# Two token parts in one 512-column matmul in the FFNs of a two-block transformer kernel

### What does this kernel compute?

```python
def swiglu(h, w_in, w_out):
    gate, up = jnp.split(h @ w_in, 2, axis=-1)
    return (jax.nn.silu(gate) * up) @ w_out
...
def swiglu_ffn(h, w_gate, w_up, w_down):
    return (jax.nn.silu(h @ w_gate) * (h @ w_up)) @ w_down
...
# first block, after each FFN:
        h_lat = layer_norm(DEEPNORM_ALPHA * h_lat + mod_lat[5] * f_lat, ln2_g[i], ln2_b[i])
# second block, after each FFN:
        x = x + 0.5 * rmsnorm(h, g[1])
```

### What does the change do?

The two matmuls with the high weights become one whose moving operand is the high and the low tokens side by side, 512 columns. Their products land in the two halves of a bank, and the third matmul adds to the first half. The halves are summed when they are read: ScalarE copies the second half to memory, VectorE adds the first half from the bank. For a pair, both banks are copied and added in one instruction each; then follow Silu, product and split, from memory. For the down blocks the copy is ScalarE's too, ahead of the addition to the residual (layer norm) or in place of the plain copy (RMS norm). Several semaphores of the recurrent section are merged, and a scratch size of the DMA is set.

```diff
-                mm(o, r(wh), r(x[:, 0, :]), first, False)
-                mm(o, r(wh), r(x[:, 1, :]), False, False)
-                return mm(o, r(wl), r(x[:, 0, :]), False, last)
+                mm(o, r(wh), r(x.rearrange("p a t -> p (a t)")), first, False)
+                return mm(o[:, 0:SEQ], r(wl), r(x[:, 0, :]), False, last)
...
-                                last = mm3(bank[:, 2 * q + g, 0:SEQ], wh[:, k, cols], wl[:, k, cols], u_parts[:, k], k == 0, k == DC - 1)
+                                last = mm3(bank[:, 2 * q + g, :], wh[:, k, cols], wl[:, k, cols], u_parts[:, k], k == 0, k == DC - 1)
...
-                            last = mm3(bank[:, m, 0:SEQ], wh[:, j, :], wl[:, j, :], hidden[:, k], k == 0, k == FC - 1)
+                            last = mm3(bank[:, m, :], wh[:, j, :], wl[:, j, :], hidden[:, k], k == 0, k == FC - 1)
...
+            def down_halves(batch, over, squares=False):
+                for m in range(DC + 1):
+                    if m < DC:
+                        over(act, m)
+                        copy(sq2[:, m, :], bank[:, m, SEQ:2 * SEQ]).then_inc(s["down_half"], 1)
+                    if squares and m:
+                        act.wait_ge(s["yb_ready"], DC * batch + m)
+                        act.activation(sq2[:, m - 1, :], yb[:, m - 1, :], ACT.Square).then_inc(s["sq_ready"], 1)
...
-                    act.activation(silu_g[:, q, :], bank[:, 2 * q, 0:SEQ], ACT.Silu).then_inc(s["silu_ready"], 1)
+                    copy(halves[:, q], bank[:, 2 * q:2 * q + 2, SEQ:2 * SEQ]).then_inc(s["half_ready"], 1)
+
+                    def silu():
+                        act.wait_ge(s["pair_free"], FC * f + i + 1 + 3)
+                        act.activation(silu_g[:, q, :], halves[:, q, 0, :], ACT.Silu).then_inc(s["silu_ready"], 1)
+
+                    def hidden_hi():
+                        act.wait_ge(s["whole_done"], FC * f + i + 1)
+                        act.activation(r(hidden[:, i, 0, :]), whole[:, q, :], ACT.Copy).then_inc(s["hid_hi"], 1)
+
                     if last:
-                        act.wait_ge(s["pair_free"], FC * f + i + 1 + 3)
-                        act.activation(r(hidden[:, i, 0, :]), whole[:, q, :], ACT.Copy).then_inc(s["hid_hi"], 1)
+                        silu()
+                        hidden_hi()
                         split_hi(*ahead, layer)
                         return
-
-                    split_hi(*ahead, layer, lambda: act.wait_ge(s["pair_free"], FC * f + i + 1 + 3))
-                    act.activation(r(hidden[:, i, 0, :]), whole[:, q, :], ACT.Copy).then_inc(s["hid_hi"], 1)
+                    split_hi(*ahead, layer, silu)
+                    hidden_hi()
...
+                    if down is not None:
+                        dve.wait_ge(s["down_half"], DC * down + m + 1)
+                        dve.tensor_tensor(sq2[:, m, :], bank[:, m, 0:SEQ], sq2[:, m, :], ALU.add)
+                        dve.drain()
+                        x = h[:, m, cols]
+                        seg = cols.start // SEQ
+                        dve.scalar_tensor_tensor(x, sq2[:, m, :], mod[:, row * DC + m, seg:seg + 1], x, ALU.mult, ALU.add).then_inc(s["r_ready"], 1)
+                        continue
...
-                    dve.wait_ge(s["silu_ready"], FC * f + i + 1)
+                    dve.wait_ge(s["half_ready"], FC * f + i + 1)
                     dve.wait_ge(s["lo_ready"], PARTS * f + i + 2)
-                    dve.tensor_tensor(whole[:, q, :], silu_g[:, q, :], bank[:, 2 * q + 1, 0:SEQ], ALU.mult).then_inc(s["pair_free"], 1)
+                    dve.tensor_tensor(halves[:, q], bank[:, 2 * q:2 * q + 2, 0:SEQ], halves[:, q], ALU.add).then_inc(s["pair_free"], 1)
                     if not last:
                         split_lo(f, *ahead)
+                    dve.wait_ge(s["silu_ready"], FC * f + i + 1)
+                    dve.tensor_tensor(whole[:, q, :], silu_g[:, q, :], halves[:, q, 1, :], ALU.mult).then_inc(s["whole_done"], 1)
...
+                    if down is not None:
+                        dve.wait_ge(s["down_half"], DC * down + m + 1)
+                        dve.tensor_tensor(yb[:, m, :], bank[:, m, 0:SEQ], sq2[:, m, :], ALU.add).then_inc(s["yb_ready"], 1)
+                        continue
```

More of the change, by code:

```diff
@@ L208, in build @@
         gated = sb("gated", [P, 2, 3, SEQ])
+        halves = sb("halves", [P, 3, 2, SEQ])
         with nc.sbuf_tensor("tokens", [P, DC, SEQ], F32) as tokens:
@@ L365, in build @@
         panel_done = [sem(f"panel_done{s}") for s in range(SLOTS)]
-        names = """cond_ready mod_ready u_ready mla_done mla_copied lat_copied lat_squared lat_ssq lat_std latn_ready mod_copied rows_turned hi_ready lo_ready hid_hi hid_ready whole_ready uhi_ready krope_ready
+        names = """cond_ready mod_ready u_ready mla_done mla_copied lat_copied lat_squared lat_ssq lat_std latn_ready mod_copied rows_turned hi_ready lo_ready half_ready whole_done down_half hid_hi hid_ready whole_ready uhi_ready krope_ready
             qr_ready s_done max_ready exp_done p_ready pt_done
@@ L371, in build @@
             parts_split parts_lo odd_lo
-            proj_done cin_ready conv_done act_ready kq_sq kq_ssq kq_std kq_ready z_ready vt_done vt_ready kt_done
-            kt_ready kk_done kk_ready kqm_ready oacc_sq oacc_ssq oacc_std y_ready
+            proj_done cin_ready conv_done act_ready head_sq head_ssq head_std kq_ready z_ready vt_done vt_ready kt_done
+            kt_ready kk_done kk_ready kqm_ready y_ready
             yb_ready sq_ready ssq_done std_ready x_ready layer_done
@@ L690, in gdn_group @@
             def gdn_group(g):
-                pe.wait_ge(s["oacc_std"], 2 * g + 2)
+                pe.wait_ge(s["head_std"], 5 * g + 2)
                 pe.wait_ge(s["gcum_ready"], 1)
@@ L723, in gdn_group @@
                         for i, b in [[(0, 1), (1, 2)], [(2, 0)]][j]:
-                            pe.wait_ge(s["kq_sq"], 3 * g + i + 1)
-                            mm(bank[:, b, :], ones, gdn_sq[:, i, :], True, True).then_inc(s["kq_ssq"], 1)
+                            pe.wait_ge(s["head_sq"], 5 * g + i + 1)
+                            mm(bank[:, b, :], ones, gdn_sq[:, i, :], True, True).then_inc(s["head_ssq"], 1)
                 project(2, 0, bank[:, 7, 0:SEQ], SEQ)
                 project(2, 1, bank[:, 7, SEQ:TOK], SEQ).then_inc(s["proj_done"], 1)
-                pe.wait_ge(s["kq_std"], 3 * g + 3)
+                pe.wait_ge(s["head_std"], 5 * g + 5)
                 project(2, 2, bank[:, 0, 0:SEQ], SEQ)
@@ L860, in gdn_group @@
                 for half in range(2):
-                    pe.wait_ge(s["oacc_sq"], 2 * g + half + 1)
-                    mm(bank[:, half * 4, :], ones, gdn_sq[:, half, :], True, True).then_inc(s["oacc_ssq"], 1)
+                    pe.wait_ge(s["head_sq"], 5 * g + half + 4)
+                    mm(bank[:, half * 4, :], ones, gdn_sq[:, half, :], True, True).then_inc(s["head_ssq"], 1)
             def mean_square(i):
@@ L1103, in norm_shift, with layer_norm @@
                     act.activation(h[:, k, cols], h[:, k, cols], ACT.Identity, bias=b[:, k:k + 1]).then_inc(s["h_ready"], 1)
-            def layer_norm(n, b, cols, following=None, between=None):
+            def down_halves(batch, over, squares=False):
[6 more added lines that the diff above has]
+                        act.activation(sq2[:, m - 1, :], yb[:, m - 1, :], ACT.Square).then_inc(s["sq_ready"], 1)
+            def layer_norm(n, b, cols, following=None, between=None, over=None):
+                if over:
+                    down_halves(None, over)
                 if following:
@@ L1261, in gdn_group @@
                         for j in range(GKH):
-                            act.activation(gdn_sq[:, j, :], k_fm[:, j, :], ACT.Square).then_inc(s["kq_sq"], 1)
+                            act.activation(gdn_sq[:, j, :], k_fm[:, j, :], ACT.Square).then_inc(s["head_sq"], 1)
                     if b == 4:
                         act.drain()
-                        act.activation(gdn_sq[:, 2, :], q_fm.rearrange("p a t -> p (a t)"), ACT.Square).then_inc(s["kq_sq"], 1)
+                        act.activation(gdn_sq[:, 2, :], q_fm.rearrange("p a t -> p (a t)"), ACT.Square).then_inc(s["head_sq"], 1)
                     for j, bk in {4: [(0, 1), (1, 2)], 5: [(2, 0)]}.get(b, []):
-                        act.wait_ge(s["kq_ssq"], 3 * g + j + 1)
-                        act.activation(gdn_std[:, j, :], bank[:, bk, :], ACT.Sqrt, bias=EPS_RMS).then_inc(s["kq_std"], 1)
+                        act.wait_ge(s["head_ssq"], 5 * g + j + 1)
+                        act.activation(gdn_std[:, j, :], bank[:, bk, :], ACT.Sqrt, bias=EPS_RMS).then_inc(s["head_std"], 1)
                 silu(7)
@@ L1308, in gdn_group @@
                         act.wait_ge(sd["od_ready"], 2 * (2 * g + 2))
-                    act.activation(gdn_sq[:, half, :].rearrange("p (a t) -> p a t", a=2), o_acc[:, 2 * half:2 * half + 2, :], ACT.Square).then_inc(s["oacc_sq"], 1)
```

(48 more changed lines are left out.)

### Where does the old version spend its time?

How to read it: one execution, slowest core, us unless ns; L and a number is a source line. 1 busy time by engine, 2 the same in 40 slices (tenths; PEclk the granted TensorE clock), 3 DMA queues, 4 the chain that set the end, 5 groups by cost and what they waited for, 6 DMA issues and landing times.

```text
span 3520.0 us, 52286 instructions
## 1 busy us (share of the span) xinstructions
PE 3158.6 (90%) x20664; PEld 2683.3 (76%) x20664; DVE 1710.6 (49%) x2707; ACT 1276.6 (36%) x2131; POOL 682.0 (19%) x622
## 2 busy tenths in 40 slices
PE   8999899999889889879889899899878979987898
PEld 1435399798368768768768789899768979976898
DVE  0214354553264575675665445464455535446454
ACT  0112243443244444444444234353224425422342
POOL 0000000000046446445546200000260000016000
PEclk9999999999889989989989999999979989997899
DMA  9110244545510020010010034434213434431243
GB/s 356 48 72 1 96 149 160 206 176 190 195 72 1 1 73 1 2 72 1 24 49 1 25 125 171 185 144 163 112 72 114 159 137 173 155 125 72 96 176 111
DMA packets 29739, 375.14 MB, mean 107 GB/s; under 512 B 3184, under 2 KB 4464, under 8 KB 4592
## 3 DMA queue, kind: packets, MB, share of 16 engines
q1 hardware_dynamic: 29552, 372.53, 28.7%
HBM read 371.47 MB, written 1.05 MB: 106 GB/s over the span
## 4 chain that ended last, share of the span: by engine, by line
PE 48%; issue 33%; DVE 8%; POOL 4%; DVEq 3%; ACT 3%; POOLq 1%; DMA 0%; ACTq 0%; PEldq 0%
PE bank L470 45%; DVE arena L1788 2%; POOL arena L1524 2%; PE bank L824 2%; DVEq L1772 1%; DVE arena L1848 1%; POOLq L1523 1%; DVEq L1790 1%; ACT arena L1041 1%; POOL arena L1522 1%; DVE alibi L1873 1%; DVE arena L1786 0%; DVEq L1901 0%; POOL arena L1489 0%; ACT arena L1281 0%
## 5 line engine op out<-in xcount | busy, mean ns | idle before, releaser
L470 PE MATMUL bank<-u_parts,ffn_arena 128*128 128x256 f32 x7392 | 904.8, 286 | 29.2 <-DVE u_parts L1580 22.4
L470 PEld LDWEIGHTS bank<-u_parts,ffn_arena 128*128 128x128 f32 x7392 | 901.8, 194 | 33.8 <-DVE u_parts L1580 18.1
L1041 ACT ACTIVATE arena<-bank 128x512 f32<-128x512 f32 (+3 forms) x573 | 324.1, 583 | 743.1 <-PE bank L470 333.5
L470 PE MATMUL bank<-arena 128*128 128x128 f32 (+5 forms) x4112 | 560.7, 294 | 27.5 <-ACT arena L1041 22.7
L470 PEld LDWEIGHTS bank<-arena 128*128 128x128 f32 (+2 forms) x4112 | 499.0, 194 | 79.8 <-issue 43.2
L470 PE MATMUL bank<-ffn_arena 128*128 128x256 f32 x3696 | 449.8, 285 | 13.2 <-DVE ffn_arena L1704 13.2
L470 PEld LDWEIGHTS bank<-ffn_arena 128*128 128x128 f32 x3696 | 448.4, 194 | 14.6 <-issue 8.5
L1684 DVE TENSOR_TENSOR ffn_arena<-ring,ffn_arena 128x1024 fp32r<-128x1024 f32 x308 | 363.0, 1222 | 71.1 <-ACT ffn_arena L1136 70.3
L1489 POOL TENSOR_TENSOR arena<-arena,con 128x512 f32<-128x512 f32 x224 | 286.9, 1304 | 295.4 <-PE bank L470 193.7
L1136 ACT ACTIVATE ffn_arena<-ring 128x1024 fp32r<-128x1024 f32 x308 | 307.2, 1049 | 87.8 <-DVE h L1654 70.1
L1679 DVE TENSOR_TENSOR ffn_arena<-ring,ffn_arena 128x704 fp32r<-128x704 f32 x224 | 189.8, 889 | 223.2 <-ACT ffn_arena L1133 223.2
(11 more groups left out here) (232 smaller groups left out, 3201.2 us busy)
## 6 DMA issues: line engine op xcount, KB each, us to landing
ring<-panels SPq DMA_DIRECT2D x136, 2048.0 KB, 8.2
ring<-downs SPq DMA_DIRECT2D x56, 1408.0 KB, 6.0
h<-h_in SPq DMA_DIRECT2D x1, 2048.0 KB, 24.6
con<-consts SPq DMA_DIRECT2D x1, 1472.0 KB, 20.2
alibi<-slopes SPq DMA_DIRECT2D x1, 1024.0 KB, 8.2
out<-h SPq DMA_DIRECT2D x1, 1024.0 KB, 4.8
par<-params SPq DMA_DIRECT2D x1, 461.5 KB, 3.2
lpar<-lparams SPq DMA_DIRECT2D x2, 191.5 KB, 5.4
```

The source lines that it names most:

```text
L470: return pe.matmul(o, w, x, start=first, stop=last)
L1041: return act.activation(o, i, ACT.Copy, scale=scale)
```

### How long did it take before?

| | |
|---|---|
| median of 3 executions | 3522.06 us (3521.21 to 3522.16) |
| span of the profiled execution | 3520.0 us |
| TensorE matmul busy | 3158.6 us, 90% |
| FFN matmuls gate and up: busy, count | 904.8 us, 7392 |
| FFN matmuls down: busy, count | 449.8 us, 3696 |
| VectorE busy, ScalarE busy | 1710.6 us (49%), 1276.6 us (36%) |
| granted TensorE clock in two stretches of 40 us inside an FFN (from 2700 and 2740 us) | 1.00 |
| the same at 1230 to 1240 us, in the recurrent section | 1.00 |

### Did it help?

Faster: a run takes 0.53% less time than it did.

The kernel after took 3507.62 us (median of five, 3498.9 to 3511.14), the kernel before 3522.16 us (five, 3521.21 to 3527.86). The ratio is 0.9947 with a 95% interval of 0.9936 to 0.9958: faster by 0.5%, some 15 to 23 us; the two medians lie 14.5 us apart. The single times of after spread over 12 us, those of before over 7 us. The profiled execution of after was a short one: span 3497.1 us against 3520.0 us.

What follows compares the result with a forecast made beforehand. TensorE was taken to bound the kernel inside the seven FFNs. The terms -36 (matmul stream), +9 (wait before the down part) and +5 (end of the down part) summed to -22 us, so 3500 us, range 3488 to 3516.

Steps and rivals of the forecast that it cites:

- one matmul instruction fewer for each weight chunk: In the seven FFNs, a triple of matmuls goes from 360 to 350 ns; over 3696 triples, -36 us.
- the wait before the down part: Where TensorE waits for the last hidden chunk, 1.92 us grows by about 1.35 us; in seven FFNs +9 us.
- the end of the down part: After the last down matmul, another copy (about 0.4 us), and a further step in three layer-normed FFNs: together +5 us.
- an elementwise chain longer than TensorE's pair: In the 154 pairs, hand-offs bring the 5.3 us chain to 5.9 against 5.6 us: 3546 us; chance of slower 0.09.

### Why was the prediction right, and where it was off?

The forecast was 3500 us with a range of 3488 to 3516 us; measured were 3507.62 us, inside the range and on the faster side, as forecast. The ratio of 0.9947 is about -19 us (-15 to -23), the two medians give -14.5 us, and -22 was forecast. (10 ns for each of 3696 chunks is 37 us, which the forecast wrote as 36.)

**The main cause, rightly named: one matmul instruction fewer for each weight chunk shortens TensorE's stream.** The forecast took TensorE's stream as what bounds the FFNs. In the recurrent section of the kernel before, 24 matmuls of 512 columns take 5.53 us, 230 ns each, and in its FFNs two of 256 columns take 240 ns; 3696 weight chunks then give -36 us. With the merged matmul alone, the evictions of before and the product of high weights and low tokens left unread, the kernel took 3488.96 us against 3522.74 us, -34 us. With the merged matmul taken apart again and all new evictions kept it took 3538.47 us: the gain is gone, pairs are 5.76 us apart as before. In the kernel after itself the stream is 36 us shorter: 25.1 us in the gate and up parts, 8.8 us in twelve down halves of each FFN and 2.2 us in the last ones. At a granted clock of 1.00 (the 2.4 GHz level) the second 256 columns cost 110 ns (230 - 120), so some 10 of the 120 ns of a 256-column matmul go with the instruction, and those were won. That the mean came out so near to 10 ns is in part luck: no stretch ran at the 350 ns forecast for a weight chunk, each ran at either 347 or 353 ns.

The Trainium skill ("TensorE: Matmul & The Clock Gate", Part 1) gives back-to-back matmuls that run warm (at the 2.4 GHz level) a fixed cost of about 2.5 ns over N / 2.4 GHz; by that figure one instruction fewer would bring an estimated 2.5 ns x 3696 = 9 us, less than the 16 us that the evictions cost. This trace doesn't agree: by that formula a 256-column matmul takes 109 ns, and in the FFN stream, where each matmul has its own weight load, it takes 120 ns; the stream won 34 us.

**Rightly sized: the wait before the down part.** TensorE waits there until the last pair is evicted. The forecast was 1.35 us more in each of seven FFNs, +9 us; the timeline shows 3.31 instead of 1.92 us, and +9.7 us in all, made of the ScalarE copy (0.60 us) and the VectorE sum (0.69 us) with their hand-offs.

**Missed: the clock behind that wait.** The sum held every term at full clock. In the kernel before the granted clock fell behind the wait in three of seven FFNs, which the forecast didn't look at; in after it fell in all seven, and the first halves of the down parts (the first 11 of 22 hidden chunks of the first output block) grew by 6.5 us in all. In the kernel before, two copies that nobody reads were added to the last eviction and nothing else was changed: the wait grew to 3.1 us and more, the clock fell in six of seven FFNs and the time rose from 3522.74 to 3538.47 us. With only the last pair of each FFN in its old form, the kernel after took 3494.45 us, with the clock falling in three of seven. Counted over the profiles of six kernels, waits of 1.8 to 2.0 us came with a fall in 9 of 21 cases, always a short one (about 1.5 us lost), and waits of 3.1 to 3.5 us in 18 of 21, ten of them long (about 2.5 us lost). Why one wait lowers the clock and an equal one doesn't is not shown. The Trainium skill (the same page, Part 1) says that the activity monitor's window runs freely, and that where in it the matmuls begin decides when the clock changes. That the same wait of 1.92 us was followed by a clock of 1.00 in one FFN and of 0.77 in another agrees with it.

**Wrong by nearly as much the other way: the end of the down part.** The forecast added 5 us for the copy (and in the layer-normed FFNs a further step) behind the last down matmul. The timeline of the kernel after shows why nothing of it lies on the path in an RMS-normed FFN:

```profile
3479.72 3.62 PE L471 MATMUL bank<-u,con 128*128 128x256 f32 x16
3479.92 0.38 ACT L1041 ACTIVATE u<-bank 128x256 f32<-128x256 f32 x1 [5.09 <-PE bank L471]
...
3480.34 0.42 DVE L1961 TENSOR_TENSOR u<-bank,u 128x256 f32<-128x256 f32 x1 [5.35 <-ACT u L1041]
3480.79 0.42 ACT L1112 ACTIVATE u<-u 128x256 f32<-128x256 f32 x1 [0.18 <-DVE u L1961]
```

When the last down matmul ends, TensorE goes straight into the matmuls that sum the squares (8 in the program, 16 records in the trace), and those of the first seven blocks keep it busy while the last block is copied, summed and squared (done at 3481.2 us; TensorE's group runs on without a gap to 3483.3 us). The same group took 3.61 us in before. In a layer-normed FFN the sums of the mean do the same: they take 3.61 us in both kernels, and the last new step ends 1.6 us after they begin. The overlooked term of +6.5 us and the needless one of +5 us nearly cancel, so the total came out better than its parts.

**The rival, an elementwise chain longer than TensorE's pair, did not come true.** The forecast estimated the ScalarE and VectorE steps of one pair at about 5.3 us, and saw a loss if hand-offs made them 5.9 us. Where ScalarE is behind, the trace shows how fast the chain can go. Timeline of ScalarE in the kernel after, at the start of a turn of the loop:

```profile
3330.13 1.28 ACT L1041 ACT_TABLE_LOAD   x1
3331.43 0.60 ACT L1041 ACTIVATE halves<-bank 128x512 f32<-128x512 f32 x1
...
3332.99 1.28 ACT L1173 ACT_TABLE_LOAD   x1
3334.29 0.42 ACT L1173 ACTIVATE gated<-halves 128x256 f32<-128x256 f32 x1
...
3337.70 0.58 ACT L1041 ACTIVATE halves<-bank 128x512 f32<-128x512 f32 x1
...
3342.55 0.58 ACT L1041 ACTIVATE halves<-bank 128x512 f32<-128x512 f32 x1
```

With the two table loads (1.28 us each) evictions start 6.27 us apart (3331.43 to 3337.70), and then ScalarE catches up at 4.85 us a pair (3337.70 to 3342.55), below TensorE's 5.55. Three pairs of banks in turn take up the delay: TensorE's idle time in the gate and up parts is 29.4 us, against 29.2 us in before.

### What carries over to other kernels?

Take the size of a merge of matmuls from two forms of the same kernel that run at full clock, by the distance of their starts, not from columns: here 9 to 10 ns a chunk came true over thousands of them. Weigh against it what a longer eviction costs at the places where TensorE waits for the last one, and look there at the granted clock too; where the wait grew from 1.9 to 3.3 us the lower clock cost about two thirds of the growth once more (6.5 us on 9.7 us), and where the old kernel got a longer last eviction as much again (9.5 us on 9.2 us). Keep the short form for the last block in front of such a wait: with the last pair alone unmerged the kernel was 13 us faster than with the change throughout.

### What was not expected of the hardware?

The merged stream has two speeds, both at a granted clock of 1.00, and each stretch keeps one. The gate and up part of an FFN runs with pairs either 5.55 or 5.65 us apart (four and three of the seven in the profile of after), the down part with halves of either 3.81 or 3.88 us, independently of each other; the kernel before always showed 5.76 and 3.96 us. Groups by form over two stretches of 30 us in the kernel after (busy us, mean ns of one), the first with pairs 5.55 us apart, from 3380 us:

```profile
L471 PE MATMUL bank<-u_parts,ffn_arena 128*128 128x512 f32 x88 | 30.6, 391 | 0.0
L471 PE MATMUL bank<-u_parts,ffn_arena 128*128 128x256 f32 x87 | 24.4, 280 | 0.0
```

and the second with pairs 5.65 us apart, from 2150 us:

```profile
L471 PE MATMUL bank<-u_parts,ffn_arena 128*128 128x512 f32 x86 | 30.4, 399 | 0.0
L471 PE MATMUL bank<-u_parts,ffn_arena 128*128 128x256 f32 x86 | 24.2, 281 | 0.0
```

The difference lies in the 512-column matmul, 8 ns of its 400. Over all seven FFNs the two speeds lie 22 x 7 x 0.10 + 16 x 7 x 0.07 = 23 us apart, more than the 12 us between the shortest and the longest time of after, so they could make that spread. The clock is a rival: the kernel before with the longer last eviction has no merged matmul and one speed only, and its times spread over 12 us too (3529.82 to 3541.73), with a mean granted clock of 0.943 in the shortest and 0.939 in the longest; in after these were 0.942 and 0.939. But two executions of after at 0.940 took 3499.78 and 3508.09 us, so the clock need not be all of it. Only one execution of each kernel was profiled, which share is whose was not tried, and what sets the speed stays open. The merged stream with the old evictions shows both speeds too, so it comes with the 512-column form and not with the evictions.
